# Expert rows gathered by quarters into partition groups and turned by VectorE instead of TensorE

**Profiler page.** How to read it: one execution, slowest core, us unless ns; L and a number is a source line. 1 busy time by engine, 2 the same in 40 slices (tenths; PEclk the granted TensorE clock), 3 DMA queues, 4 the chain that set the end, 5 groups by cost and what they waited for, 6 DMA issues and landing times.

```text
span 2269.9 us, 25739 instructions
## 1 busy us (share of the span) xinstructions
PE 2035.4 (90%) x8654; PEld 1302.4 (57%) x8654; DVE 967.0 (43%) x2173; ACT 706.0 (31%) x1662; POOL 353.9 (16%) x386
## 2 busy tenths in 40 slices
PE   6999989998993999999479899899979949999992
PEld 3555558886883444444145455588868834444441
DVE  3245368888335111111333344688873341111113
ACT  2023258887110111111020232688861101111110
POOL 1242140001000111111013412300010001111110
PEclk9999999999995999999799999999989959999996
DMA  6020211212226588888540213012212266888886
GB/s 260 28 84 26 89 30 29 57 29 94 84 102 249 217 323 326 332 324 324 219 162 28 84 34 110 1 38 48 72 51 104 101 236 253 323 334 334 322 327 238
DMA packets 101597, 364.62 MB, mean 161 GB/s; under 512 B 19075, under 2 KB 27885, under 8 KB 85101
## 3 DMA queue, kind: packets, MB, share of 16 engines
q1 hardware_dynamic: 81900, 325.41, 39.9%
q0 software_dynamic: 18432, 33.60, 3.9%
q10 hardware_dynamic: 1152, 4.19, 0.5%
HBM read 321.18 MB, written 75.50 MB: 175 GB/s over the span
## 4 chain that ended last, share of the span: by engine, by line
PE 81%; DVE 9%; issue 3%; DMA 2%; POOL 2%; ACT 2%; POOLq 0%; SPq 0%; another core or an unknown queue 0%; ACTq 0%; DVEq 0%
PE PS L1803 19%; PE PS L1524 13%; PE PS L1824 10%; PE PS L1759 8%; PE PS L1684 6%; PE PS L1658 6%; PE PS L1551 5%; PE PS L1671 4%; PE PS L1792 3%; POOL mem L560 1%; PE PS L1736 1%; DVE mem L1187 1%; DMA mem<-y_rows 1%; PE PS L1616 1%; PE PS L1724 1%
## 5 line engine op out<-in xcount | busy, mean ns | idle before, releaser
L1803 PE MATMUL PS<-mem 128*128 128x512 f32 x1024 | 451.8, 594 | 0.0
L1803 PEld LDWEIGHTS PS<-mem 128*128 128x128 f32 x1024 | 195.5, 191 | 245.3 <-issue 245.3
L1524 PE MATMUL PS<-mem 128*128 128x384 f32 (+1 forms) x1024 | 331.0, 479 | 0.0
L1420 DVE SCALAR_TENSOR_TENSOR mem<-mem,PS 128x256 f32<-128x256 f32 x64 | 27.0, 422 | 588.5 <-ACT mem L881 588.5
L1524 PEld LDWEIGHTS PS<-mem 128*128 128x128 f32 x1024 | 191.4, 190 | 120.3 <-issue 2.9
L801 ACT ACTIVATE mem<-mem 128x1024 f32<-128x1024 f32 (+7 forms) x288 | 221.2, 770 | 81.1 <-DVE mem L1187 81.1
L1187 DVE CUSTOM_DVE_ANT_0 mem<-PS,mem 128x1024 f32<-128x1024 f32 (+7 forms) x288 | 210.5, 754 | 67.0 <-PE PS L1658 64.7
L1824 PE MATMUL PS<-mem 128*128 128x512 f32 x512 | 231.9, 596 | 2.6 <-ACT mem L890 2.6
L1684 PEld LDWEIGHTS PS<-mem 128*128 128x128 f32 x1728 | 216.8, 192 | 21.8 <-issue 10.5
L558 POOL TENSOR_SCALAR mem<-mem 128x1 f32<-128x1 f32 (+4 forms) x126 | 51.2, 406 | 1117.1 <-DVE mem L1222 445.5
L1684 PE MATMUL PS<-mem 128*128 128x64 f32 x1728 | 215.5, 270 | 0.0
(11 more groups left out here) (255 smaller groups left out, 2448.7 us busy)
## 6 DMA issues: line engine op xcount, KB each, us to landing
mem<-in_exp_w SPq DMA_DIRECT2D x192, 1024.0 KB, 8.0
mem<-y_rows SPq DMA_DIRECT2D x32, 512.0 KB, 7.1
mem<-in_w_in SPq DMA_DIRECT2D x6, 1536.0 KB, 7.5
k_stack<-qk_parts SPq DMA_DIRECT2D x36, 256.0 KB, 4.4
q_stack<-qk_parts SPq DMA_DIRECT2D x36, 256.0 KB, 6.7
out<-mem SPq DMA_DIRECT2D x2, 4096.0 KB, 20.5
mem<-in_w_out SPq DMA_DIRECT2D x16, 512.0 KB, 7.0
mem<-out SPq DMA_DIRECT2D x16, 512.0 KB, 4.2
```

What stands on the lines that cost most here:

```text
L1524: ins = MM(bank(b, 0, n), xnT[:, k, tile(i)], w_in_sb[g % 2][:, k, 0:n], start=(k == 0), stop=(k == KC - 1))
L1803: ins = MM(bank(2 + k), xgT[k][:, m, :], w_ex[w][0][:, :, m, :], start=(m == 0), stop=(m == KC - 1))
```

**Starting point.**

- median of 3 runs: 2272.84 us
- span of the profiled execution: 2269.9 us
- TensorE matmul busy: 2035.4 us (90%)
- VectorE, ScalarE, GpSimd busy: 967.0, 706.0, 353.9 us
- share of TensorE in the chain that ended last: 81%
- of it the up matmuls (L1803), down (L1824), turn of rows (L1792): 19%, 10%, 3%
- 750 to 1050 us (experts of the first layer): DMA share, GB/s: 0.74 to 0.89, 277 to 333
- 750 to 1050 us: TensorE busy, granted clock: 50 of every 50 us, 1.00

**Reference program.**

```python
D_MODEL = 1024; SEQ = 1024; DEPTH = 2; N_GROUPS = 4; EXPERTS_PER_GROUP = 8; TOP_K = 2; D_EXPERT = 256

for l in range(DEPTH):
    ...
    x = x + concat(y_lru, y_diff, y_mla) @ w_out[l]
    x = x + hierarchical_moe(rms_norm(x, norm2_g[l]), ...)

def hierarchical_moe(h, wg, bg, we, be, w1, w3, w2):
    ...                       # top-1 group, then top-2 experts in it: 2048 (token, expert) rows
    x_rows = x_pad[row_tok].reshape(n_blk, ROW_BLOCK, D)   # rows sorted by expert, padded to 128
    def expert_block(args):
        xb, e = args
        return (jax.nn.silu(xb @ w1[e]) * (xb @ w3[e])) @ w2[e]
    y_rows = lax.map(expert_block, (x_rows, blk_expert)).reshape(n_rows, D)
    y = jax.ops.segment_sum(y_rows * row_w[:, None], row_tok, num_segments=N + 1)[:N]
```

**Modification.** The rows of an expert come in four gathers of 256 columns each. Gather q takes the 32 rows 32q to 32q+31 of the block, and partition p takes the quarter p // 32 of row 32q + p % 32, from the table seen as 4096 rows of 256. One block transpose of VectorE (32 by 32 blocks) then puts all 1024 columns on the partitions, where before eight transposes of TensorE and two multiplies did. The gain is multiplied on when the normalised rows are made, with the gain broadcast to all partitions (`g2row`). The indices of the quarters come from four small matmuls with a constant (`fold`). The overflow loop is changed alike.

```diff
-        gidx = ctx.enter_context(nc.sbuf_tensor("gidx", [P, NBLK], I32))
+        gidx = ctx.enter_context(nc.sbuf_tensor("gidx", [P, 4 * NBLK], I32))
...
-        xgp = [x.rearrange("t (p k) -> t k p", k=KC) for x in xg]
+        xgq = [x.rearrange("p (q j k) -> p k q j", q=4, k=KC) for x in xg]
+        fold = at(96 * KB, 4, P)
...
+                src = a["rows"][bass.ds(l, 1), R_G2:R_G2 + KC, :].rearrange("o r p -> o (r p)")
+                sp.dma_start(g2row, src.to_broadcast([P, D])).then_inc(s_wr, 16)
...
+                sp.dma_start(fold[:, :, :].rearrange("p a b -> p (a b)"), a["c_fold"]).then_inc(s_bc, 16)
...
+                h2q = h2d.rearrange("r (q c) -> (r q) c", q=4)
+
+                def gather(dst, b, signal):
+                    for q in range(4):
+                        at_q = bass.IndirectOffsetOnAxis(ap=gidx[:, NBLK * q + b:NBLK * q + b + 1], axis=0)
+                        nc.gpsimd.indirect_dma_start(dst[:, 256 * q:256 * q + 256], None, h2q[:, :], at_q,
+                                                     bounds_check=4 * SEQ - 1, oob_is_err=False).then_inc(signal, 16)
...
                     if b >= 2:
-                        pool.wait_ge(m_tx, 2 * (b - 1))
-                    gather(xg[b % 2], h2d, gidx[:, b:b + 1], g_x[b % 2], SEQ - 1)
+                        pool.wait_ge(m_xt, b - 1)
+                    gather(xg[b % 2], b, g_x[b % 2])
...
-                        V.tensor_tensor(h2T[i % 2][:, 4 * c:4 * c + 4, :], bank(4 + c).rearrange("p (a b) -> p a b", a=4),
-                                        spread(prm[:, R_G2 + 4 * c:R_G2 + 4 * c + 4], 2, [P, 4, P]),
-                                        ALU.mult).then_inc(dv_h2T, 1)
+                        V.tensor_copy(h2T[i % 2][:, 4 * c:4 * c + 4, :],
+                                      bank(4 + c).rearrange("p (a b) -> p a b", a=4)).then_inc(dv_h2T, 1)
...
-                    V.tensor_scalar(h2[i % 2], xr[i % 2], xrs[:, i % 2:i % 2 + 1], None, ALU.mult).then_inc(dv_h2, 1)
+                    V.scalar_tensor_tensor(h2[i % 2], xr[i % 2], xrs[:, i % 2:i % 2 + 1], g2row, ALU.mult,
+                                           ALU.mult).then_inc(dv_h2, 1)
...
-                V.tensor_copy(gidx[:, :], r_yrow).then_inc(dv_idx, 1)
...
+                dve.wait_ge(pe_r, 3)
+                V.tensor_scalar(gidx[:, :], bank(5, 0, 4 * NBLK), 4.0, c_quarter, ALU.mult, ALU.add).then_inc(dv_idx, 1)
...
-                    for c in range(2):
-                        dve.wait_ge(m_tx, 8 * b4 + 2 * b + c + 1)
-                        V.tensor_tensor(xgT[k][:, 4 * c:4 * c + 4, :], bank(c).rearrange("p (a b) -> p a b", a=4),
-                                        spread(prm[:, R_G2P + 4 * c:R_G2P + 4 * c + 4], 2, [P, 4, P]),
-                                        ALU.mult).then_inc(m_xt, 1)
+                    dve.wait_ge(g_x[k], l * (32 * E) + (128 * b4 + 64 * (b // 2) + 64))
+                    V.transpose(xgT[k].rearrange("p (k q j) -> p k q j", k=KC, q=4), xgq[k]).then_inc(m_xt, 1)
...
-                def turn_rows(b4, b):
-                    k = b % 2
-                    first = isinstance(b4, int) and 4 * b4 + b == 0
-                    pe.wait_ge(g_x[k], l * (8 * E) + (32 * b4 + 16 * (b // 2) + 16))
-                    for c in range(2):
-                        if not first:
-                            pe.wait_ge(m_xt, 8 * b4 + 2 * b + c - 1)
-                        for m in range(4):
-                            ins = TR(bank(c, m * P, m * P + P), xgp[k][:, 4 * c + m, :], ident)
-                        ins.then_inc(m_tx, 1)
+                pe.wait_ge(s_bc, 48)
+                pe.wait_ge(dv_slot, 3)
+                for q in range(4):
+                    ins = MM(bank(5, NBLK * q, NBLK * q + NBLK), fold[:, q, :], r_yrow, start=True, stop=True)
+                ins.then_inc(pe_r, 1)
...
                         up(it, b + 1)
                         turn_hidden(it, b)
-                        turn_rows(it, b + 2)
                         down(it, b)
```

More of the change, by code:

```diff
@@ L155, in constants @@
     misc[:, 116:244] = np.arange(P)[None, :]
+    misc[:, 260] = p[:, 0] // 32
     misc[:, 244:252] = np.arange(T)[None, :] * P + p - NO_ROW
@@ L159, in constants @@
     mats = np.concatenate([np.eye(P, dtype=np.float32), np.ones((P, P), np.float32), tri], 1)
-    return {"c_dist": dist, "c_mask": mask, "c_rope": np.ascontiguousarray(rope), "c_misc": misc, "c_mats": mats}
+    fold = np.zeros((P, 4, P), np.float32)
+    for q in range(4):
+        for i in range(P):
+            fold[32 * q + i % 32, q, i] = 1.0
+    return {"c_fold": fold.reshape(P, 4 * P), "c_dist": dist, "c_mask": mask, "c_rope": np.ascontiguousarray(rope), "c_misc": misc, "c_mats": mats}
 def build(nc, a, out):
@@ L172, in build @@
         KB = 256
-        MEM = 206 * KB + 128
+        MEM = 206 * KB
         def rounded(name, word, *shape, parts=P):
@@ L266, in build @@
         xg = [at(48 * KB + 4 * KB * k, D) for k in range(2)]
-        xgp = [x.rearrange("t (p k) -> t k p", k=KC) for x in xg]
+        xgq = [x.rearrange("p (q j k) -> p k q j", q=4, k=KC) for x in xg]
+        fold = at(96 * KB, 4, P)
         yo = [at(56 * KB + 4 * KB * k, D) for k in range(2)]
-        xgT = [at(RD + 24 * KB + 4 * KB * k, KC, P) for k in range(2)]
+        xgT = [at(RD + 24 * KB + 4 * KB * k, KC * P) for k in range(2)]
         yg = [[at(8 * KB * k + 4 * KB * m, D) for m in range(2)] for k in range(NYG)]
@@ L278, in build @@
         dist, mask = new(SEQ), new(SEQ)
+        g2row = at(top[0], D)
         tabq, tabk = new(T, 2, MR), new(T, 2, MR)
@@ L285, in build @@
         c_j, c_eps, c_nh = misc[:, 88:103], misc[:, 103:104], misc[:, 104:116]
-        c_iota, c_yrow = misc[:, 116:244], misc[:, 244:260]
+        c_iota, c_yrow, c_quarter = misc[:, 116:244], misc[:, 244:260], misc[:, 260:261]
         wuq = new(2, MH * MQK)
@@ L356, in build @@
         s_row, s_bc, s_wq, s_wr, s_wab, s_wout, s_xrs = (
-            sem(n) for n in ("param_rows_in", "param_bcast_in", "latent_w_in", "router_w_in",
+            sem(n) for n in ("param_rows_in", "param_bcast_and_fold_in", "latent_w_in", "router_w_and_norm2_gain_in",
                              "lru_gate_w_in", "w_out_in", "x_rows_saved"))
@@ L394, in build @@
         s_w2 = [sem(f"w2_{k}_in") for k in range(4)]
-        m_tx, m_xt, m_up, m_th, m_u, m_h, m_ht, m_hte, m_dn, m_y = (
-            sem(n) for n in ("rows_turned", "rows_out", "up", "tanh", "silu", "hidden", "hidden_turned",
+        m_xt, m_up, m_th, m_u, m_h, m_ht, m_hte, m_dn, m_y = (
+            sem(n) for n in ("rows_out", "up", "tanh", "silu", "hidden", "hidden_turned",
                              "hidden_out", "down", "y_evacuated"))
         s_yg = [sem(f"y_rows{k}_in") for k in range(NYG)]
-        o_free, o_w, o_tx, o_xt, o_up, o_th, o_u, o_h, o_ht, o_hte, o_dn, o_y, o_st = (
-            sem("ov_" + n) for n in ("free", "w_in", "rows_turned", "rows_out", "up", "tanh", "silu", "hidden",
+        o_free, o_w, o_xt, o_up, o_th, o_u, o_h, o_ht, o_hte, o_dn, o_y, o_st = (
+            sem("ov_" + n) for n in ("free", "w_in", "rows_out", "up", "tanh", "silu", "hidden",
                                      "hidden_turned", "hidden_out", "down", "y", "stored"))
@@ L600, in _ @@
                     pool.wait_ge(s, 16 * (T // 2))
-                def gather(dst, table, index, signal, bound):
-                    nc.gpsimd.indirect_dma_start(dst, None, table[:, :], bass.IndirectOffsetOnAxis(ap=index, axis=0),
-                                                 bounds_check=bound, oob_is_err=False).then_inc(signal, 16)
+                h2q = h2d.rearrange("r (q c) -> (r q) c", q=4)
[4 more added lines that the diff above has]
+                                                     bounds_check=4 * SEQ - 1, oob_is_err=False).then_inc(signal, 16)
                 def gather_rows(b):
                     if b >= 2:
-                        pool.wait_ge(m_tx, 2 * (b - 1))
-                    gather(xg[b % 2], h2d, gidx[:, b:b + 1], g_x[b % 2], SEQ - 1)
+                        pool.wait_ge(m_xt, b - 1)
+                    gather(xg[b % 2], b, g_x[b % 2])
                 def scatter(src, index, signal):
@@ L628, in _ @@
                         pool.wait_ge(o_free, j + 1)
-                        gather(xg[0], h2d, gidx[:, E + j:E + j + 1], g_ov, SEQ - 1)
+                        gather(xg[0], E + j, g_ov)
                         pool.wait_ge(o_y, j + 1)
@@ L1308, in _ @@
                     dve.wait_ge(pl_x1, i + 1)
+                    if i == 0:
+                        dve.wait_ge(s_wr, 32)
                     if i >= 2:
@@ L1399, in _ @@
                 link(V.tensor_scalar(r_second, r_yrow, float(SEQ), -float(SEQ), ALU.is_ge, ALU.mult))
-                link(V.tensor_tensor(r_yrow, r_yrow, r_second, ALU.add))
-                V.tensor_copy(gidx[:, :], r_yrow).then_inc(dv_idx, 1)
-                dve.wait_ge(dv_idx, 1)
```

(37 more changed lines are left out.)

**Predicted.** TensorE was taken to bound the expert stage, with about a tenth of the DMA engines free. The sum was 2272.8 - 5 (steady part) + 9 (two stage starts) = 2277 us, range 2266 to 2294.

**After the run.** About level: a run takes 0.45% more time than it did.

The changed kernel takes 2282.73 us (median of 19 runs, 2280.07 to 2291.25) against 2272.62 us for the kernel before, timed beside it. The ratio is 1.0045, with a 95% interval of 1.0037 to 1.0054: about 10 us slower, 8 to 12 by the interval.

The account below looks back on a forecast made before the run.

Parts of the forecast that it names:

- The main cause: Expert stage: the eight transposes, 1.04 us per expert, stand in a wait for ScalarE's copy, so little of 60 us goes.
- The gain in the steady part: Experts in the steady part: 0.17 less 0.10, about 0.08 us won per expert, 5 us over both layers.
- The start of the stage: Start of each layer's expert stage: index matmuls, more gather issues and block transpose make up matmuls start about 2.4 us later.
- The clock: First up matmuls of each layer: longer idle and no transposes to raise TensorE's clock cost some 2 us more.
- The gain multiply: Gain multiplied on the hidden rows: costs nothing but some tenths of a us once per layer.
- The strongest rival: Gathers in the expert stage: small packets queue and land late, 1 us stall per expert, 2335 us; slower overall given 0.27.

**Why the prediction was right.**

**The outcome.** A small loss was forecast, 2277 us with a range of 2266 to 2294 us; it was 2282.73 us, ratio 1.0045. The direction and the mechanism held, several terms were mis-sized, and one was not seen. By the stretches of the two traces the loss is 10.5 us where 4 were forecast: 3 us are gain in the steady part that did not come, 3 us an unseen wait at the end of the program. Both lie inside the stated range, which was wide enough for them without having named them.

**The main cause, right.** TensorE's eight transposes of an expert's rows were expected to give back almost nothing, as they stand in a wait. So it is. The change takes 1.04 us of transposes per expert from the engine that is busy for 250 us of 250, and an expert gets 0.03 us shorter, because they filled a wait: the down matmuls need ScalarE's copy of the turned hidden rows, and without the transposes they still begin only 0.99 to 1.11 us after that turn begins, where it was 1.09 us with them. With nothing but the transposes left out of the kernel before, 346.46 us pass from the first to the last turn of hidden rows in a layer, instead of 347.28 us. With the copy made early, the changed kernel takes 2245.20 us (ratio 0.9847) and the kernel before with the same edit 2276.51 us (ratio 0.9998). So the wait, and not transfers or VectorE, held the gain back. The profile before already had it, in the last expert but one of a layer, which runs without the transposes: a wait of 0.53 us for that copy and an only 0.17 us shorter way to the down matmuls. The Trainium skill (Perfetto Trace Analysis, Identifying the Most-Contended Engine) says that matmul busy time is not a good measure of how close a kernel is to roofline. This case agrees that it misleads, with 250.00 us busy of 250 before, 236.41 us after, and the same 326 GB/s of weights and rows.

**The gain in the steady part, too large.** 0.08 us per expert and 5 us in all were forecast (the lines it was read from give 0.17 less 0.10, that is 0.07 us and 4 us); it was 0.86 us per layer, 1.7 us in all. The wait of 0.53 us was read from one expert, called the last but in fact the last but one, and that one stands outside of the hardware loop. Outside of the loop the forecast holds: the first four distances from hidden turn to hidden turn in a layer and the two ahead of the last fell from 11.39 to 11.41 us to 11.31 or 11.32 us. In the loop, which has 24 of the 32 experts, the wait is 0.61 us and the distance 11.38 to 11.39 us, 0.02 us less than before. At the first expert of each pass of four the wait is 0.73 us, and its distance of 11.51 to 11.52 us is no shorter than before. Why the same instructions wait longer in the loop was not tried.

**The start of the stage, right in sum by errors that cancel.** The first up matmuls were forecast 2.4 us later in each layer (the forecast's own terms add up to 2.1), and 2.3 us were measured. The four index matmuls and their waits cost 2.3 us instead of 1 (the first gather goes out 11.30 us, instead of 9.01, after the beginning of the matmuls that compute the places of the rows). The three further pieces of the first expert's rows cost 1.8 us instead of 3.9 (the first issue to the rows in use: 6.31 us instead of 4.55), for the last piece is there 2.1 us after its issue began, and not 4.5. From the rows to the up matmuls it is 2.06 us instead of 3.81, where the block transpose takes 2.0 us and not 1.2.

**The clock, right.** Some 2 us per layer were forecast for up matmuls that begin after a longer idle, with no transposes ahead to raise the clock; it was 1.65 and 2.0 us. With 56 idle transposes in the gap the first 32 up matmuls took 14.00 us instead of 16.61 us. Of the two reasons the missing transposes are the larger: the granted clock stood at 0.50 in both kernels when the first rows came, and with the transposes alone left out of the kernel before the 32 matmuls already took 16.22 and 16.44 us, against 14.96 and 15.06 us with them. The other 0.4 and 0.6 us may be the longer idle; that was not tried by itself.

**The gain multiply, slightly more.** Some tenths were forecast; on the last tile of each layer it is 1.29 us instead of 0.75. With this part alone put into the kernel before, no difference can be measured (ratio 0.9993, 0.9979 to 1.0006).

**The end of the program, not seen.** Between the last packet of the output and the end of the span lie 3.8 to 3.9 us in all four kernels with four gathers per expert, and 0.8 to 0.9 us in the four others. The kernel before with the gathers alone split in four has it too. That is 3.0 us of the loss that no row of the profile before could have told.

**The strongest rival, wrong.** Rows that come late for lack of room among the transfers were feared, at 2335 us. A piece landed 6.4 us after its issue in the median, where the whole rows took 9.8 us. By an estimate from these rows, three issues of 1.3 us each and then 6.4 us, the last piece is there 10.3 us after the first issue, so about as late as the whole rows. After the first two experts of a layer no block transpose waited for its rows, and with the gathers alone split in four a layer's experts took 347.29 us instead of 347.28. The DMA engines' share of 0.86 and more, on which that fear rested, holds from 800 us on; in the first 57 us of the expert stage it is 0.59. VectorE had 1.1 us to spare ahead of the next up matmuls (its transpose ended at 887.46 us, they began at 888.54 us), not 2.

**What to carry to other kernels.**

Before work is taken off a busy engine, look at what the instruction behind it waits for: if another engine's result is due at the same moment, only the difference is won, and an iteration at the edge of the loop often shows it already. Such a change pays only together with the reorder that takes the new wait away: here the two together gave 1.5%, and either alone gave no time that could be measured. TensorE work that is moved out of the start of a stage also takes its share in raising the clock with it (1.65 and 2.0 us here), and index steps and transfers that are put there lengthen it (2.3 and 1.8 us per layer).

**What the runs showed of the hardware.**

VectorE's block transpose of 128x1024 float32 took 2.03 us (2006 to 2035 ns, 64 times), where an instruction of VectorE with two multiplies on the same size took 1.28 us (16 times). The Trainium skill (Vector Engine (DVE) Microarchitecture Reference, The reshape front-end and per-opcode configuration) has it at one element per cycle and lane. By the clock of 0.96 GHz that the Trainium skill (VectorE: DVE Perf Modes, Specifications) gives, that is an estimate of 1.07 us, and the measurement, which is nearly twice that, decides. Here the source is read with a stride of eight elements; whether that or the four-byte type makes the difference was not tried.

Transposes alone raise TensorE's clock. In the run with 56 idle ones the granted clock went from 0.50 to 1.00 while TensorE did nothing else (they begin at 729.33 us):

```profile
729.00:731.00 2.00, 2.00 (x11) 2.00 (x11) 0.41 (x1) 0.00 (x0) 0.08 (x1) 0.50 0.00 0
731.00:733.00 2.00, 2.00 (x16) 2.00 (x15) 0.00 (x0) 0.00 (x0) 1.69 (x2) 0.75 0.04 8
733.00:735.00 2.00, 2.00 (x20) 2.00 (x19) 0.00 (x0) 0.00 (x0) 1.52 (x2) 1.00 0.34 103
```

The small matmuls ahead of them are not what raised it: in the changed kernel, which has the same ones and no transposes behind them, the granted clock was still 0.50 in the windows from 735 to 746 us.

The Trainium skill (TensorE: Matmul & The Clock Gate, Part 4: PE-mode transpose) has it that the full clock doesn't engage for transposes; for these float32 ones the rows say otherwise, and they decide.

A program with 320 indirect transfers ended 3.8 to 3.9 us after its last packet, one with 128 after 0.8 to 0.9 us (four kernels each). What happens in that time no row shows, and it was not tried whether it grows with their number.
